# A third split gate unit, sums and high halves reordered, and x first on one queue, in a gated decoder step

## The edit

The GATES stage gets a third split unit (unit 3 of the stage, tiles 46 and 47). Its high and low halves have buffers of their own, laid over `gated`/`m` and over `glu`; the gates' sums have six rows in place of a ring of four. VectorE makes its low halves ahead of the mixing, and the gates' sums are moved up among the mixing steps. ScalarE makes the high halves of the B units at tiles 52, 53 and 54 instead of 50, 51 and 53, and the first of B in two parts, one on each side of the square. Both halves of x are issued first on SP's queue; taps and state are issued behind unit 3; the warm-up has 26 products instead of 20; and the taps of the first two convolution tiles are spread singly between the early low halves. The sum for `c_var` is taken at tile 56 instead of 53.

```diff
-WARM_UP = 20
+WARM_UP = 26
-GATES_SPLIT = (4, 5)
+GATES_SPLIT = (3, 4, 5)
-SPLIT_SLOTS = 4
+SPLIT_SLOTS, EXTRA_SLOT = 4, 4
-          "mix0": 44, "mix1": 45, "mix2": 47, "mix3": 48, "c_mean": 49, "c_var": 53,
+          "mix0": 44, "mix1": 45, "mix2": 47, "mix3": 48, "c_mean": 49, "c_var": 56,
...
-GATES_HIGH_AT = (43, 44)
-B_HIGH_AT, B_LOW_AT = (48, 50, 51, 53, 57, 58), (55, 55, 55, 55, 57, 58)
+GATES_HIGH_AT = (42, 43, 44)
+B_HIGH_AT, B_LOW_AT = (48, 52, 53, 54, 57, 58), (55, 55, 55, 55, 57, 58)
+TAPS_BEHIND = 3
...
         def _(sp):
             load_x(sp, 0)
+            load_x(sp, 1)
...
-                if c == PIECEWISE:
+                if c == TAPS_BEHIND:
                     sp.dma_start(taps[:, :, :], io["taps"]).then_inc(taps_loaded, 16)
                     sp.dma_start(state_rows, io["state"]).then_inc(hist_loaded, 16)
...
             act.dma_start(cols[:, :], io["cols"]).then_inc(cols_loaded, 16)
-            load_x(act, 1)
...
+                    elif slot_of(q) == EXTRA_SLOT:
+                        act.wait_ge(side_added, SIDE_SUMS * len(SIDE_TILES))
...
                 if j == C_SQUARE_AT:
+                    high_parts(HIGH_AFTER[j], (0,))
                     act.wait_ge(c_centred, 1)
                     act.activation(sq[:, :, 0:N], xa[:, :, :], ACT.Square).then_inc(c_squared, 1)
...
-                high_parts(HIGH_AFTER.get(j, []))
+                high_parts(HIGH_AFTER.get(j, []), (1,) if j == C_SQUARE_AT else (0, 1))
...
-            dve.wait_ge(taps_loaded, 16)
-            taps_of((0, 1), 3)
             low_half(0, 0)
             low_half(0, 1)
-            taps_of((0, 1), 4)
+            dve.wait_ge(taps_loaded, 16)
+            dve.wait_ge(hist_loaded, 16)
+            dve.tensor_copy(glu[:, :, SAMP:SAMP + HIST], state_rows.rearrange("p (k t) -> p k t", k=KD)).then_inc(hist_placed, 1)
+            dve.wait_ge(hist_placed, 1)
             for q in range(1, N_EARLY):
+                taps_of((0, 1), 1)
                 for part in range(2):
                     low_half(q, part)
                     early_sum(EARLY_TILES[2 * q - 2 + part])
...
-            taps_of((0, 1), TAPS - 13)
+            taps_of((0, 1), TAPS - 6 - (N_EARLY - 1))
...
+            low_half(N_EARLY, 0)
+            low_half(N_EARLY, 1)
             dve.wait_ge(u_done, KB)
             for q in range(4):
...
                 if q == 1:
-                    low_half(N_EARLY, 0)
-                    low_half(N_EARLY, 1)
+                    low_half(N_EARLY + 1, 0)
+                    low_half(N_EARLY + 1, 1)
+                    gates_sum(GATES_TILES[0])
                 if q == 2:
-                    low_half(N_EARLY + 1, 0)
-            gates_sum(GATES_TILES[0])
+                    gates_sum(GATES_TILES[1])
+                    low_half(N_EARLY + 2, 0)
+                    low_half(N_EARLY + 2, 1)
+                    gates_sum(GATES_TILES[2])
+                    gates_sum(GATES_TILES[3])
...
-            low_half(N_EARLY + 1, 1)
-            gates_sum(GATES_TILES[1])
+            gates_sum(GATES_TILES[4])
+            gates_sum(GATES_TILES[5])
             dve.wait_ge(c_squared, 1)
             sum_tiles(sq, N, KD, sq)
-            gates_sum(GATES_TILES[2])
-            gates_sum(GATES_TILES[3])
```

More of the change, by code:

```diff
@@ L167, in slot_of @@
 def slot_of(q):
-    return EARLY_SLOTS[q % 2] if q < N_EARLY else (q - N_EARLY) % SPLIT_SLOTS
+    if q < N_EARLY:
+        return EARLY_SLOTS[q % 2]
+    return EXTRA_SLOT if q == N_EARLY else (q - N_EARLY - 1) % SPLIT_SLOTS
 def earlier_split(q):
@@ L255, in build @@
         v_first = place["next"]
-        xa, gated, m = sb("xa", [KD, N]), sb("gated", [KD, N]), sb("m", [KD, N])
+        xa = sb("xa", [KD, N])
+        gated_at = place["next"]
+        gated, m = sb("gated", [KD, N]), sb("m", [KD, N])
         end, place["next"] = place["next"], first
@@ L272, in build @@
         end, place["next"] = place["next"], first
-        h_hl, h_16, a_rows = sb("h_hl", [KD, 2, W], F32R), sb("h_16", [KD, W], F16), sb("a_rows", [4, W])
+        h_hl, h_16 = sb("h_hl", [KD, 2, W], F32R), sb("h_16", [KD, W], F16)
+        rows_at = place["next"]
+        a_rows = sb("a_rows", [4, W])
+        assert place["next"] <= end
+        place["next"] = rows_at
+        gates_rows = sb("gates_rows", [len(GATES_TILES), N])
         assert place["next"] <= end
@@ L293, in build @@
         h, vn = sb("h", [KD, W]), sb("vn", [KB, N])
+        glu_at = place["next"]
         glu, conv = sb("glu", [KD, GLU_W]), sb("conv", [KD, N])
@@ L302, in build @@
         assert place["next"] <= nc.sbuf_usable_end
+        end = place["next"]
+        place["next"] = glu_at
+        w_lo.append(sb("w_lo_extra", [CHUNK_W * P], F16))
+        place["next"] = gated_at
+        w_hi.append(sb("w_hi_extra", [CHUNK_W * P], F32R))
+        assert place["next"] <= gated_at + 2 * KD * N * 4
+        place["next"] = end
         window_rows = pe_out.rearrange("p k t -> p (k t)")[:, 0:2 * KD * HIST].rearrange("p (s k t) -> p s k t", s=2, k=KD)
@@ L433, in gates_row @@
         def gates_row(j):
-            return a_rows[:, GATES_TILES.index(j) % 4, 0:N]
+            return gates_rows[:, GATES_TILES.index(j), :]
         def wait_aux(eng, name):
@@ L694, in root, with high_parts @@
                 act.activation(std[:, 0:n], aux_bank(name)[:, 0:n], ACT.Sqrt, bias=eps[:, 0:1]).then_inc(std_done, 1)
-            def high_parts(chunks):
+            def high_parts(chunks, parts=(0, 1)):
                 for q in chunks:
@@ L704, in high_parts @@
                     act.wait_ge(w_loaded[SPLIT[q] % SLOTS], 16 * (SPLIT[q] // SLOTS + 1))
-                    for part in range(2):
+                    for part in parts:
                         high, _, raw = split_part(q, part)
@@ L1046, in _ @@
             dve.tensor_scalar(h_16[:, :, :], h[:, :, :], F16_MAX, -F16_MAX, ALU.min, ALU.max).then_inc(h_16_done, 1)
-            dve.wait_ge(taps_loaded, 16)
-            dve.wait_ge(hist_loaded, 16)
-            dve.tensor_copy(glu[:, :, SAMP:SAMP + HIST], state_rows.rearrange("p (k t) -> p k t", k=KD)).then_inc(hist_placed, 1)
-            dve.wait_ge(hist_placed, 1)
             steps, last_step = {"n": 0}, {}
@@ L1161, in low_parts @@
                     yield
+            dve.wait_ge(window_copied, 2)
+            dve.wait_ge(products_made, SIDE_GROUPS * len(SIDE_TILES))
+            low_half(N_EARLY, 0)
+            low_half(N_EARLY, 1)
             dve.wait_ge(u_done, KB)
```

## The computation

```python
h  = rmsnorm(x, g_mix);  z = h @ w_in + b_in      # x: 1024 prompt rows + 8x4 sample rows, D = 1024
glu = z[:, :C_A] * sigmoid(z[:, C_A:2*C_A])       # branch A, C_A = 1024
ya = silu(layernorm(causal_depthwise_conv(glu, width=31))) @ w_a_out
u, v = split(gelu(z[:, 2*C_A:2*C_A+2*C_B]))       # branch B, C_B = 1536
yb = (u * chunk_mix(layernorm(v))) @ w_b_out      # masked 128x128 mixing, 8 groups
x = x + (sigmoid(g_a) * ya + sigmoid(g_b) * yb) @ w_o     # g_a, g_b: the rest of z
x = x + square(relu(rmsnorm(x) @ w_ff1)) @ w_ff2  # D_FF = 4096
x = x + sigmoid(rmsnorm(x) @ w_pg + b) * (p @ w_pe)
y = rmsnorm(x)          # outputs: y, the conv windows, the normalised v rows; all float32
```

## Baseline

| | before |
|---|---|
| median of 3 runs | 291.75 us |
| profiled execution, its own time | 292.93 us |
| its span on the slowest core | 291.2 us (cores 289.4 to 291.2) |
| PE busy | 279.8 us (96%) |
| DVE busy | 253.4 us (87%) |
| ACT busy | 205.1 us (70%) |
| POOL busy | 97.7 us (34%) |
| weight units: 77 of 1024 KB on SP's queue | median 17.7 us from issue to landing |
| x, first half, SP's queue, 324 KB | 5.0 us to landing |
| x, second half, ACT's queue, 324 KB | 8.5 us to landing |

### One profiled run, no edit

How to read it: one execution, slowest core, us unless ns; L and a number is a source line. 1 busy time by engine, 2 the same in 40 slices (tenths; PEclk the granted TensorE clock), 3 DMA queues, 4 the chain that set the end, 5 groups by cost and what they waited for, 6 DMA issues and landing times.

```text
span 291.2 us, 6698 instructions; the slowest of 8 cores (289.4 to 291.2 us)
## 1 busy us (share of the span) xinstructions
PE 279.8 (96%) x2634; PEld 272.7 (94%) x2634; DVE 253.4 (87%) x503; ACT 205.1 (70%) x413; POOL 97.7 (34%) x116
## 2 busy tenths in 40 slices
PE   8899999999899998999999999999999999999892
PEld 8799899999899998999999999999999999999891
DVE  1479999999999599989479989999999999885884
ACT  3456799997959736967067793959688686784583
POOL 1073365986690061001134551453524000112100
PEclk9999999999999999999999999999999999999999
DMA  6999999999999999999999999999999999998001
GB/s 143 309 336 326 335 329 333 328 256 342 317 312 348 333 341 344 321 293 329 334 341 321 305 329 331 333 342 309 329 335 318 334 345 335 335 331 300 12 2 74
DMA packets 13711, 87.16 MB, mean 299 GB/s; under 512 B 1648, under 2 KB 2416, under 8 KB 3824
## 3 DMA queue, kind: packets, MB, share of 16 engines
q1 hardware_dynamic: 12384, 84.51, 87.8%
q10 hardware_dynamic: 1296, 2.23, 3.0%
HBM read 85.13 MB, written 1.60 MB: 298 GB/s over the span
## 4 chain that ended last, share of the span: by engine, by line
DVE 42%; PE 30%; DMA 10%; ACT 7%; issue 6%; POOL 3%; DVEq 0%; POOLq 0%; ACTq 0%
DVE w_lo L1078 24%; PE acc L508 18%; DMA weights_ring<-weights_in 7%; PE acc L533 7%; PE acc L541 4%; DVE acc L1070 3%; DMA x<-x_in 3%; ACT w_hi L707 3%; DVE halves L1275 3%; DVE relu L1280 2%; ACT vn L799 2%; DVE vsq L1003 1%; DVE f L1155 1%; POOL h_hl L942 1%; DVE rstd L1021 1%
## 5 line engine op out<-in xcount | busy, mean ns | idle before, releaser
L1078 DVE SCALAR_TENSOR_TENSOR w_lo<-weights_ring,w_hi 128x1024 f16<-128x1024 f32 x94 | 116.7, 1276 | 7.0 <-ACT w_hi L707 7.0
L707 ACT ACTIVATE w_hi<-weights_ring 128x1024 fp32r<-128x1024 f32 x94 | 93.6, 1046 | 15.5 <-DMA weights_ring<-weights_in 11.5
L508 PE MATMUL acc<-h,weights_ring 128*128 128x132 f32 (+1 forms) x608 | 71.1, 276 | 0.0
L508 PEld LDWEIGHTS acc<-h,weights_ring 128*128 128x128 f32 x608 | 70.0, 189 | 0.0
L1070 DVE SCALAR_TENSOR_TENSOR acc<-glu,pt,acc 128x128 f32<-128x128 f32 x145 | 38.3, 344 | 0.0
L533 PE MATMUL acc<-f_hl,w_hi 128*128 128x264 f32 x256 | 35.4, 290 | 0.2 <-DVE f L1155 0.2
L533 PE MATMUL acc<-xg_hl,w_hi 128*128 128x264 f32 x224 | 33.9, 293 | 0.1
L533 PEld LDWEIGHTS acc<-f_hl,w_hi 128*128 128x128 f32 x256 | 32.2, 189 | 0.4 <-POOL f_hl L965 0.4
L965 POOL TENSOR_TENSOR f_hl<-f,f_hl 128x264 fp32r<-128x264 f32 x16 | 19.1, 1195 | 34.1 <-ACT f L868 34.1
L533 PEld LDWEIGHTS acc<-xg_hl,w_hi 128*128 128x128 f32 x224 | 28.8, 189 | 0.3 <-DVE relu L1280 0.3
L738 ACT ACTIVATE prod<-glu,pt 128x128 f32<-128x128 f32 x90 | 28.7, 390 | 0.0
(11 more groups left out here) (153 smaller groups left out, 442.3 us busy)
## 6 DMA issues: line engine op xcount, KB each, us to landing
weights_ring<-weights_in SPq DMA_DIRECT2D x77, 1024.0 KB, 17.7
weights_ring<-first_tiles_in SPq DMA_DIRECT2D x4, 512.0 KB, 10.2
v_out<-v_kept SPq DMA_DIRECT2D x1, 792.0 KB, 21.8
wm<-ws_t_in ACTq DMA_DIRECT2D x1, 512.0 KB, 9.8
bs_p<-bs_p_in ACTq DMA_DIRECT2D x1, 512.0 KB, 18.9
x<-x_in SPq DMA_DIRECT2D x1, 324.0 KB, 5.0
x<-x_in ACTq DMA_DIRECT2D x1, 324.0 KB, 8.5
y_out<-m SPq DMA_DIRECT2D x1, 264.0 KB, 2.1
```

What stands on the lines that cost most here:

```text
L508: last = pe.matmul(bank(j, n), w, operand(k), start=k == 0, stop=k == depth - 1)
L707: act.activation(high, raw, ACT.Copy, scale=UP).then_inc(w_hi_done, 1)
L1078: dve.scalar_tensor_tensor(out=lower, in0=raw, scalar=UP, in1=high.bitcast(F32), op0=ALU.mult, op1=ALU.subtract).then_inc(w_lo_done, 1)
```

## Forecast, written ahead of the run

TensorE (96% busy) and the DMA engines were both taken as full, the weight stream holding the end; about 0.5 us of TensorE's lead, perhaps some tenths more, would count, giving 291.0 us, range 289.4 to 292.0 us.

## Measured

The edit cost 6.8% of the run time.

The changed kernel takes 311.84 us, the median of 6 runs (311.60 to 312.45), against 291.86 us for the kernel before beside it (291.69 to 292.06). The ratio is 1.0684, with a 95% interval from 1.0667 to 1.0702: 6.8% slower.

A forecast was written before the change was run, and what follows sets the result against it.

The forecast's parts named there:

- TensorE should then run about 2.5 to 3 us ahead from the gates on.: TensorE's total lead from the gates on: cheaper split tiles, shorter waits at the start and gates, some 0.5 us small waits.
- The gate part: GATES stage: two more split tiles at 1.51 us against 1.86 us native save about 0.7 us, and a wait goes.
- a wait of 0.82 us: TensorE's wait in the gates, to be removed because the third unit's low halves come in time; 0.82 us.
- Little of it reaches the end: Last stages: last weights still land near 265.8 us, last rows at about 270.5 to 271 us; TensorE gains about 0.5 us.
- The start: Kernel start: second half of x comes two to three microseconds sooner, removing a 0.73 us wait and perhaps as much again.
- the wait of 0.73 us for the norm's total: TensorE's wait at the start, to go because the second half of x no longer shares with the first weights.
- The case for slower: Weight stream: x wholly ahead pushes it back by 324 KB, about 1 us, giving 292.6 us; slower by over 0.2%: chance 0.12.

## Looking back

### Why the prediction was wrong

**The main cause.** The forecast was 291.0 us, the kernel took 311.84 us. The granted clock of TensorE fell to 0.81 of full speed for some 160 us on one to four pairs of cores in every execution; the forecast had nothing for that. Two fences show the pace of split tiles (of the same size, of stage F1 and of stage O), first with the full clock (before, core 0), then with the clock at 0.81 (after, core 0); the columns are start, duration and instruction:

```profile
176.54 1.21 PE L533 MATMUL acc<-xg_hl,w_hi 128*128 128x264 f32 x8
...
178.04 1.21 PE L533 MATMUL acc<-xg_hl,w_hi 128*128 128x264 f32 x8
```

```profile
178.61 1.35 PE L554 MATMUL acc<-m_hl,w_hi 128*128 128x264 f32 x8
...
180.32 1.35 PE L554 MATMUL acc<-m_hl,w_hi 128*128 128x264 f32 x8
```

A split tile takes 1.71 us from start to start instead of 1.50. Taken for the whole stretch, 161 us at a pace 1.71/1.50 = 1.14 times as slow cost about 161 x (1 - 1/1.14) = 20 us, an estimate (native tiles slow down a little more: 16 of their products last 2.34 us instead of 1.97). That is what the cores in question lost (309.8 against 290.0 us on core 0). The step that failed: the forecast took the clock of the old profile, full in all slices, as given, and had no case in which it could change.

**What brought it about.** It is the changed start: both halves of x first on SP's queue, taps and state behind unit 3, 26 warm-up products, taps thinned out. With this start and no change in the gates the kernel took 313.87 us and the clock fell in 6 of 6 executions, and on the same chip the changed kernel took 313.58 us and fell in 6 of 6, where the kernel before fell in 8 of 19. On that chip, too, the kernel before with nothing changed but 26 warm-up products fell in 6 of 11, and the third split unit with the start of the kernel before and 26 products in 2 of 10. So neither of these two makes the fall the rule. The change did not invent the fall: the kernel before has it in 10 of its 68 timed executions (0 of 6 in the first measurement, then 0 of 26, 8 of 19 and 2 of 17). It turned an accident into the rule.

**The likeliest trigger within the start** is the pause at the variance sum of v, the small product of TensorE that waits for VectorE's sum of squares. The start widened it from 0.80 us to as much as 2.22 us. With that product moved one tile later, which leaves a wait of at most 0.44 us and all else of the start as it is, the kernel took 291.65 us on one chip and 291.46 us on another and fell in 2 of 10 and 0 of 12. This is strong, but not a proof: the unaltered changed kernel, which fell in 12 of 12 over two other sessions, was not run beside either, and the chips differ.

**What stays open.** The pause alone was not shown to be enough, and on one chip the counts don't follow it. There the changed kernel with 20 warm-up products kept pauses of 1.63 to 2.23 us and never fell in 10 executions, while the one with the pause closed fell in 2 of 10; the kernel before with a pause of 1.31 us never fell in 10 either, nor did the kernel before in 26. Whether the pause needs the long warm-up beside it wasn't tried on a chip that falls easily. Nor does the width on a core decide whether that core falls: in the changed kernel one core fell behind 1.09 us, and two with 2.22 us did not. That a joint restart of the cores trips a limit is an argument, not a result: the times of each core count from its own start, and the fall came 4 us after the restart in one session and 10 to 12 us after it in the other.

**"TensorE should then run about 2.5 to 3 us ahead from the gates on."** Too much, and what the step left out is where the likeliest trigger lies. TensorE was 1.16 us ahead at the mean of v (68.63 against 69.79 us on core 0). But a few us later it waits for VectorE's sum of the squares, and VectorE, busy almost without a gap through the convolution, was only 0.33 us earlier. The wait grew from 0.80 to 1.63 us and gave most of the lead back. On core 2, whose clock stayed full, TensorE began stage B, right behind the gates, 1.4 us earlier than before (120.22 against 121.63 us) and not 2.5 to 3 us; on core 7, whose clock had been at its lower level behind the pause, it was not earlier at all (121.82 against 121.76 us). The wait stood in the trace of before as one line with 0.80 us of idle time. The forecast went from the start to the gates and did not ask what the earlier engine would run into between them.

**The gate part.** Two more split tiles were to save 0.7 us and a wait of 0.82 us to go. The price of the tiles was right: a split tile takes 1.51 us and a native one 1.89 us. The wait shrank to 0.24 us and did not go. Together this brought 1.0 us instead of some 1.5: from the variance sum to the first tile of B TensorE took 43.54 us before and 42.52 us after (core 2).

**"Little of it reaches the end", some 0.5 us, because the weight stream is full.** Too small by half. With the third unit and the start of the kernel before it took 290.65 us against 291.66, 1.0 us less (ratio 0.9966, 0.9952 to 0.9981), and the same with 26 warm-up products. The forecast read the end from one core. Of the eight cores of that profile three (4, 6 and 7) have a weight transfer in the chain of the last stages; on the other five, among them core 1 with 291.1 us, TensorE's own products lead to the end. The second-last of ScalarE's high halves shows it, first on core 7, where it waited for its transfer, then on core 2 of the same execution:

```profile
265.87 2.01 ACT L707 ACTIVATE w_hi<-weights_ring 128x1024 fp32r<-128x1024 f32 x2 [3.93 <-DMA weights_ring<-weights_in]
```

```profile
260.90 2.01 ACT L707 ACTIVATE w_hi<-weights_ring 128x1024 fp32r<-128x1024 f32 x2 [1.44 <-DMA weights_ring<-weights_in]
```

Core 2 had slack in its stream, so there an earlier TensorE could end it earlier. With the third unit and the start of the kernel before core 7 began that half at 260.06 us, and no core had a transfer in that part of its chain.

**The start.** Forecast as worth something for TensorE and little for the end; the wait of 0.73 us for the norm's total did go, but nothing of it reached the time. The whole change with the pause closed had ratios of 0.9993 (0.9981 to 1.0006) and 0.9973 (0.9952 to 0.9994), no better than the 0.9966 of the gate part alone.

**The case for slower.** It was put at 292.6 us, by x holding up the weights by 1 us. No such loss shows: on the cores whose clock stayed up the span was 288.5 to 290.9 us, against 289.4 to 291.2 us before. The slower side came by another way and was twenty times as large as the gain at stake.

### What to carry to other kernels

When a change makes one engine earlier, follow it to the next wait on an engine that is not earlier; here the lead became a pause of TensorE on all cores. Such a pause may cost more than its own length: with the full changed start and a pause of up to 2.2 us the clock fell in 18 of 18 executions and took 20 us, and with the pause closed in 2 of 22, though on other chips. So put the small product that needs another engine's sum far enough behind other tiles that it never waits; it is one tile's shift. And look at the view of the cores first: here cores that differed by 20 us had clocks of 0.90 and 0.99, and that was the whole difference. And a few executions on one chip do not tell how often the clock will fall; run the kernel under suspicion and its variant side by side on the same chip.

### What was not expected of the hardware

- The granted clock fell to 0.81 by pairs of cores (0 and 1, 2 and 3, 4 and 5, 6 and 7), also with only one pair, and came back after some 160 us while TensorE was fully busy. Most executions in which it fell end at 310 to 314 us, whichever kernel it was; a few took 303 to 304 us or 328 to 333 us.
- The same kernel before fell in 0 of 26, 8 of 19 and 2 of 17 executions on three chips.
- Behind a pause of 1.9 to 2.2 us in a stretch otherwise full, some cores had TensorE at its lower level for 3 to 4 us, and others with the same pause did not. In the changed kernel with 20 warm-up products five of eight cores had it and ended at 289.0 to 290.4 us, the other three at 287.6 to 288.6 us.
